# Zero decay at a core's first real token in place of a prefix mask in the RG-LRU recurrence, and another order of the last tanhs and gates of that stage

## The edit

The mask over the 896 prefix columns of U is gone. A scan step is h = A·h + U, so a zero in A at a column drops all that came before it. POOL now multiplies A at the 8 columns 0, 128, ..., 896 by an input of 8 values (zero where the core's real tokens begin) and zeroes A at the column ahead of the sample tokens. It does so once ACT has finished A (`a2`), beside DVE's products. DVE itself writes the initial state into that column of U before the scan. In the last tile ACT does `r_tanh(3)` and copies k0 ahead of its square root; DVE does `r_gate(2)` at the tile's start rather than behind `make_lo` of k0.

```diff
-        PMR = KEA[:, 0:PRE]
+        PMR = KEA[:, 0:DT]
...
             for t in range(DT):
-                pool.wait_ge(S("u_raw"), t + 1)
-                U, A = LRU_U[t % 2], LRU_A[t % 2]
-                link(pool.memset(U[:, LP:XS0], 0.0))
-                pool.tensor_copy(U[:, XS0 - 1:XS0], PV[:, t, V_H0:V_H0 + 1])
-                pool.memset(A[:, LP:XS0], 0.0)
-                link(pool.tensor_tensor(U[:, 0:PRE], U[:, 0:PRE], PMR, MUL))
-                pool.sem_inc(S("u"), 1)
+                pool.wait_ge(S("a2"), t + 1)
+                A = LRU_A[t % 2]
+                starts = A[:, 0:LP:P]
+                link(pool.tensor_tensor(starts, starts, PMR, MUL))
+                link(pool.memset(A[:, XS0 - 1:XS0], 0.0))
+                pool.sem_inc(S("a_set"), 1)
...
                     for i in range(2):
                         make_hi(f"k0.{i}")
+                    r_tanh(3)
+                    copy_out("k0", QK[:, 1, 0:2])
                 act.wait_ge(S("uvar"), t + 1)
...
             lru_gates(DT - 1)
-            copy_out("k0", QK[:, 1, 0:2])
...
-            r_tanh(3)
             for c in range(PT - 1, -1, -1):
                 gate_ln(c)
...
                 A, U, T1, Tq, xc = LRU_A[t % 2], LRU_U[t % 2], lb[6], KEA[:, PRE:PRE + XCW], lb[2 + t % 2]
+                if t == DT - 1:
+                    r_gate(2)
                 dve.wait_ge(S("a2"), t + 1)
...
                 if t == DT - 1:
                     for i in range(2):
                         make_lo(f"k0.{i}")
-                    r_gate(2)
                 dve.wait_ge(S("umul"), t + 1)
                 link(tt(U[:, 0:XCW], U[:, 0:XCW], T1[:, 0:XCW], MUL))
-                dve.sem_inc(S("u_raw"), 1)
+                link(dve.tensor_copy(U[:, XS0 - 1:XS0], PV[:, t, V_H0:V_H0 + 1]))
                 if t == DT - 2:
                     r_gate(1)
-                dve.wait_ge(S("u"), t + 1)
+                dve.wait_ge(S("a_set"), t + 1)
                 link(dve.tensor_tensor_scan(T1[:, 0:XCW], A[:, 0:XCW], U[:, 0:XCW], 0.0, MUL, ADD))
```

More of the change, by code:

```diff
@@ L251 @@
     "wlow": (P, DT, 48), "walpha": (RANK + 1, GH * DK), "wax": (P, DT, P), "pv": (P, DT, NV),
-    "pq": (P, CT, NQ), "gn": (P, 2), "tm": (P, 2, SH), "pmt": (P, PT + 2), "pmr": (P, PRE),
+    "pq": (P, CT, NQ), "gn": (P, 2), "tm": (P, 2, SH), "pmt": (P, PT + 2), "pmr": (P, DT),
     "s_gla": (P, GH, DV), "s_ssd": (P, 512), "memT": (P, DT, M), "kts": (P, DT, M), "vs": (P, 2, D)}
@@ L2279 @@
             xT=np.ascontiguousarray(x.reshape(PT, P, DT, P).transpose(1, 2, 0, 3).reshape(P, DT, PRE)),
-            pmt=pmt, pmr=np.ascontiguousarray(np.broadcast_to(real[None], (P, PRE))),
+            pmt=pmt, pmr=np.ascontiguousarray(np.broadcast_to((np.arange(DT) != NCORES - 1 - c).astype(np.float32)[None], (P, DT))),
             s_gla=np.ascontiguousarray(i["state_gla_S"][0, c].transpose(1, 0, 2)),
```

## The computation

```python
def rg_lru_branch(x_in, gate_in, h0, conv_buf, conv_w, conv_b, wa, ba, wx, bx, lam):
    xc, new_buf = causal_conv(x_in, conv_buf, conv_w, conv_b)
    xb = xc.reshape(b_, l_, LRU_BLOCKS, LRU_BLOCK)
    r = jax.nn.sigmoid(jnp.einsum('blki,kij->blkj', xb, wa).reshape(b_, l_, LRU_WIDTH) + ba)
    i = jax.nn.sigmoid(jnp.einsum('blki,kij->blkj', xb, wx).reshape(b_, l_, LRU_WIDTH) + bx)
    log_a = -LRU_C * r * jax.nn.softplus(-lam)
    a = jnp.exp(log_a)
    u = jnp.sqrt(-jnp.expm1(2.0 * log_a)) * (i * xc)
    a_cum, h_from_zero = lax.associative_scan(_lru_combine, (a, u), axis=1)
    h = a_cum * h0[:, None] + h_from_zero
    return h * jax.nn.gelu(gate_in), h[:, -1], new_buf
```

## Where the time went without the edit

| | |
|---|---|
| time, median of 3 runs | 833.61 us (832.74 to 833.64) |
| the profiled execution's own time | 834.49 us |
| its span (slowest core, core 3) | 833.0 us; the cores lie between 828.3 and 833.0 us |
| PE busy | 806.9 us, 97% of the span |
| DVE, ACT, POOL busy | 46%, 36%, 4% |
| chain that ended last, by engine | PE 92%, DMA 3%, ACT 2%, issue 2%, DVE 1%, POOL 0% |

### One profiled run, no edit

How to read it: one execution, slowest core, us unless ns; L and a number is a source line. 1 busy time by engine, 2 the same in 40 slices (tenths; PEclk the granted TensorE clock), 3 DMA queues, 4 the chain that set the end, 5 groups by cost and what they waited for, 6 DMA issues and landing times.

```text
span 833.0 us, 16101 instructions; the slowest of 8 cores (828.3 to 833.0 us)
## 1 busy us (share of the span) xinstructions
PE 806.9 (97%) x5806; PEld 753.2 (90%) x5806; DVE 385.6 (46%) x649; ACT 297.6 (36%) x540; POOL 29.9 (4%) x60
## 2 busy tenths in 40 slices
PE   3999999999989999999999999999999999999996
PEld 3899999999868988899899999999689989999996
DVE  3885576665464164201357666787352121222111
ACT  6746876866984142112323122222030121100100
POOL 1001101111110000000000000000100000000000
PEclk9999999999989999999999999999999999999999
DMA  8824543234401335224432324334978837888884
GB/s 232 264 76 153 153 139 106 90 112 139 164 27 63 106 124 149 92 102 155 150 114 78 127 77 127 103 114 136 304 247 264 267 102 252 267 278 291 285 272 145
DMA packets 39520, 134.16 MB, mean 161 GB/s; under 512 B 6177, under 2 KB 7201, under 8 KB 38802
## 3 DMA queue, kind: packets, MB, share of 16 engines
q1 hardware_dynamic: 35378, 119.20, 45.1%
q0 software_dynamic: 1520, 8.42, 3.1%
q10 hardware_dynamic: 2544, 5.51, 2.1%
HBM read 127.77 MB, written 5.34 MB: 160 GB/s over the span
## 4 chain that ended last, share of the span: by engine, by line
PE 92%; DMA 3%; ACT 2%; issue 2%; DVE 1%; POOL 0%; DVEq 0%; SPq 0%; ACTq 0%; POOLq 0%
PE PS L643 34%; PE PS L629 22%; PE PS L1172 5%; PE PS L766 5%; PE PS L807 5%; PE PS L688 3%; PE PS L669 3%; DMA W<-wch 2%; PE PS L620 2%; PE PS L719 2%; PE PS L828 2%; PE PS L1131 1%; DMA hX<-xP 1%; PE PS L895 1%; PE PS L775 1%
## 5 line engine op out<-in xcount | busy, mean ns | idle before, releaser
L629 PE MATMUL PS<-Hh,Wh 128*128 128x344 f32 x392 | 126.9, 324 | 0.0
L643 PEld LDWEIGHTS PS<-hO,W 128*128 128x128 f32 x1024 | 121.6, 190 | 4.6 <-issue 3.7
L629 PE MATMUL PS<-Hh,Wl 128*128 128x344 f32 x392 | 125.2, 319 | 0.0
L629 PE MATMUL PS<-Hl,Wh 128*128 128x344 f32 x392 | 125.2, 319 | 0.0
L643 PE MATMUL PS<-hO,W 128*128 128x136 f32 x1024 | 124.4, 280 | 0.0
L643 PE MATMUL PS<-L,W 128*128 128x136 f32 x832 | 97.7, 279 | 0.3 <-DVEq L2134 0.3
L643 PEld LDWEIGHTS PS<-L,W 128*128 128x128 f32 x832 | 96.9, 190 | 0.7 <-issue 0.7
L629 PEld LDWEIGHTS PS<-Hh,Wh 128*128 128x128 f32 x392 | 73.6, 188 | 0.7 <-issue 0.7
L629 PEld LDWEIGHTS PS<-Hl,Wh 128*128 128x128 f32 x392 | 73.7, 188 | 0.0
L629 PEld LDWEIGHTS PS<-Hh,Wl 128*128 128x128 f32 x392 | 73.7, 188 | 0.0
L1188 ACT ACTIVATE L<-PS 128x336 f32<-128x336 f32 (+3 forms) x96 | 31.9, 367 | 57.4 <-PE PS L777 24.4
(11 more groups left out here) (345 smaller groups left out, 1313.1 us busy)
## 6 DMA issues: line engine op xcount, KB each, us to landing
W<-wch SPq DMA_DIRECT2D x211, 512.0 KB, 5.0
hX<-xP SPq DMA_DIRECT2D x8, 516.0 KB, 11.5
XR<-xT ACTq DMA_DIRECT2D x5, 448.0 KB, 4.3
L<-xT ACTq DMA_DIRECT2D x3, 448.0 KB, 3.5
GA<-memT SPq DMA_DIRECT2D x2, 512.0 KB, 18.6
m_scr<-GA POOLq DMA_DIRECT2D x1, 1024.0 KB, 5.8
L<-vs POOLq DMA_DIRECT2D x1, 1024.0 KB, 14.5
HA<-kts POOLq DMA_DIRECT2D x1, 1024.0 KB, 18.2
```

Source lines behind the costliest of these rows:

```text
L629: mm = pe.matmul(bank(f"{name}:{g}")[0:m, 0:n], A[:, k], X[:, k, c0:c0 + n], start=k + p == 0, stop=k == DT - 1 and p == 2)
L643: mm = pe.matmul(bank(job)[:, i * n:(i + 1) * n], raw(u)[:, k], X[:, k], start=k == 0, stop=k == DT - 1)
```

## Timing with the edit

The kernel now needs 0.55% less time.

| | before | after |
|---|---|---|
| time of the kernel, median of 5 runs | 833.15 us | 828.77 us |
| ratio | | 0.9945, 95% interval 0.9931 to 0.996 |
| spans of the 8 cores | 828.3 to 833.0 us | 823.2 to 826.8 us |
| PE's first product to gao, mean of 8 cores | 211.46 us | 211.31 us |
| gao to the first og0 product, mean (range) | 74.24 us (73.99 to 75.02) | 69.06 us (69.04 to 69.08) |

The account below looks back on a forecast made before the run. PE, busy 97% of the span, was taken as the bound, waiting only at the last LRU tile's handover to GLA. Scan 3.1 us plus clock 2.3 us gave 5.4 us off 833.5: 828.2 us, between 826.9 and 830.5.

Parts of the forecast that it names:

- the gain hangs on the scan's start: Last LRU tile's handover to GLA: the chain of waits runs through DVE's product, POOL's mask and DVE's scan; scan 3.1 us sooner.
- the wait of 1.1 us: PE's wait for r_gate(2), whose bank ga4 needs: ends, so PE reaches key tile 5 at 241.9 instead of 243.0.
- The size of the step: Scan starts near 238.1 instead of 241.24, 3.1 us sooner; with the tail still 4.6 us, PE goes on at 242.7.
- the wait left over after the change: PE's wait at key tile 5 for log_gates(6): 0.8 us remains, shorter than the 1.1 us one, so the clock should hold.
- ScalarE's square root: Last tile: ACT's tanh and copy ahead of the root delay it some 0.6 us (estimate), covered by DVE's split of k0.
- The clock, 2.3 us: Key tile 5's 24 products take 5.34 us at clock 0.51, the next such tile 3.05; 2.3 us more, expected to go.
- The step that failed: At PE's handover waits: the remaining 0.8 us is shorter than the 1.1 us wait, so the clock was expected to hold.
- Mask work of the earlier tiles worth nothing: LRU tiles before the last: removing their mask work gains nothing, since PE does not wait there.
- later waits for weights, or ACT's logarithms, take the gain back: Behind the handover: the 5.4 us return as waits, time stays 833.5 us; chance of within 0.2% was 0.08.
- The forecast gain of 5.4 us: Handover to GLA: 3.1 us from the scan's sooner start plus 2.3 us from the clock.

## Afterwards

### Why the forecast of 828.2 us came out, and which of its steps did not hold

The main cause: in the last tile of the LRU stage POOL multiplied 896 prefix columns by a mask between DVE's last product and DVE's scan, 3.3 us from the product's end to the scan's start, and the matrix products of the next stage waited for work that DVE does behind that scan. With the mask taken off this path the scan starts 0.4 us behind the product, and key tile 5, the product that waited, starts 17.6 to 17.7 us after the first gate-logit product in place of 20.8 to 20.9, on all eight cores. The second half of the cause is the clock: behind the shorter wait of 0.7 us its 24 products run at the upper level, 3.09 us, where they took 5.34 on the slowest core before and 4.35 to 4.60 on six of the others. The stretch that holds both, from the first gate-logit product to the first projection behind the key tiles, fell from 74.0 to 75.0 us to 69.1; the kernel from 833.15 to 828.77 us.

Point by point:

- That the gain hangs on the scan's start, and not on the wait of 1.1 us that PE has before it, for a gate product (`r_gate(2)`) on DVE: held. With the zero decay but the old order of tanhs and gates the stretch took 70.1 us in the mean; with the new order but the old mask 74.3, as before (74.2), and the kernel 832.10 and 832.39 us beside 832.18 before. Removing the 1.1 us wait by the order alone only made the next wait longer, 3.6 us, because the scan set its end. With the zero decay in place the order is worth a further 1.1 us in the mean (70.1 to 69.1): 0.3 us on cores whose clock held either way (69.4 to 69.1), as a wait of 0.7 us takes the place of the one of 1.1 us, and the rest by the clock, which fell behind the 1.1 us wait on six of fourteen cores. This is shown for the stretch; for the whole kernel the zero decay with the old order gave one time, 831.19 us, and spans 2.5 us shorter than before in the mean, so how the 4.4 us divide between the two parts is not shown.
- The size of the step, by which the scan and with it key tile 5 come sooner: 3.1 us was forecast, 3.2 measured, and this agreement is in part luck. The forecast left the product's end in its place and put 0.2 us between it and the scan. Counted from the first gate-logit product, the product on DVE ended 0.4 us sooner, as `r_gate(2)` no longer stands between it and the step ahead of it on DVE, the split of the key weights k0, and to the scan it took 0.43 us: two misses that cancel. The line that stood there before (chain of core 3: start, us, what):

```profile
236.44 0.35 DVE RZ L1646
```

- Of the 3.2 us some 2.5 are the mask's path, 0.4 the product's sooner end, and 0.35 a gap that the forecast did not see: before, the last tile's scan started 0.55 us behind the end of the mask, the scans of the other tiles 0.2. With the zero decay in the last tile alone the gap stayed, the wait left over was 1.05 to 1.09 us, and the clock fell behind it on four of six cores. So the wait left over after the change, 0.8 us forecast and 0.70 to 0.74 measured, and the clock that held behind it, hang on a gap whose going was not forecast and whose cause is open.
- ScalarE's square root, which now waits for a tanh and a copy, came 0.5 to 0.6 us later (0.6 forecast) and ended 0.9 us ahead of DVE's split of k0: covered, as forecast.
- The clock, 2.3 us: held on two of the eight cores (2.3 and 2.5 us), one of them the slowest; on the other six its part was 1.5 us (from key tile 5's start to the next key tile's 5.6 us before, 4.1 after). With 24 products filling most of the wait and the mask left in place, the stretch was 1.4 to 2.5 us shorter than with the wait idle, so the loss is the idle time's and separate from the wait.
- The step that failed: the forecast took it from one core that a wait of 1.1 us leaves the clock alone. In that same profiled execution the clock fell behind this wait on four of the eight cores. Core 0 shows it, first in PE's timeline (start, us, and in brackets the wait ahead and what ended it), then in the busy time of a window, the granted clock third from the end:

```profile
235.60 1.95 PE L750 MATMUL PS<-HTA 17*128 17x512 f32 x4 [1.08 <-DVE RZ L1646]
244.45 0.36 PE L766 MATMUL PS<-Wh,Hh 128*128 128x256 f32 x1 [1.28 <-DVEq L1820]
```

```profile
237.00:242.00 5.00, 5.00 (x26) 4.43 (x24) 2.12 (x1) 4.73 (x8) 2.86 (x4) 0.66 0.08 19
```

There key tile 6 took 1.5 us longer, and that was hidden, as the wait for the scan was 1.28 us instead of 2.83. Over before, after and the experiments, waits of 1.05 to 1.13 us were followed by the lower level on 14 of 28 cores, waits of 0.56 to 0.74 us on none of 14, waits of 1.28 to 1.31 us on all 4 and of 2.8 to 3.7 us on all 18. The conclusion that the clock holds behind the 0.7 us wait was right, by less room than the forecast thought. The Trainium skill, page "TensorE: Matmul & The Clock Gate", section "What's actually happening", says that the monitor which sets this clock runs freely and does not restart with a kernel; one and the same wait may then end either way, and the traces agree, with 14 of 28.
- Mask work of the earlier tiles worth nothing: held. From PE's first product to the first gate-logit product it took 211.5 us before and 211.3 after in the mean, with 210.8 to 212.1 on single cores.
- That later waits for weights, or ACT's logarithms, take the gain back: this did not come. PE's waits for weights sum to 3.0 us over the eight cores before and 2.0 after, and behind key tile 5 PE has no new wait up to the first projection.
- What the forecast did not have: about 480 us into the kernel, at 32 products of 8x8, the clock fell on five of eight cores of the changed kernel and on two before, and each such dip costs 1.4 to 1.6 us. That gave 0.6 us back in the mean, of 5.2 gained in the stretch. The dip goes with the clock that held earlier: over all kernels of this case, on cores that were in no long stretch at a lower clock in either place, it came on 16 of 19 where the clock had held in the stretch and on 6 of 27 where it had fallen there. It does not need the zero decay, as it came on all four such cores with the old mask and the filled wait. Why it goes with a held clock stays open. The forecast gain of 5.4 us (833.6 to 828.2) was measured as 4.4.

### What to carry to other kernels

When the matrix engine is busy 97% of the time, look at its few waits, and at each for what sets its end: here it was a helper engine's step between two instructions of a third engine, and only in the last tile; a shorter path to the wait's start was worth nothing while that end stayed. The Trainium skill, page "Perfetto Trace Analysis", section "Optimization Strategies", says the same in general, to work on the engine that blocks the idle matrix engine; here taking POOL's step off the path, with what came with it, let the waiting product start 3.2 us sooner. Add the time at the lower clock behind a wait as a term of its own, and read it on all cores, as one core's trace does not tell what the others do. Then follow the clock to the end of the kernel: here a clock that was kept in one place was more often lost in another.

### What the runs showed of the hardware

- Waits of TensorE of 1.05 to 1.13 us were followed by the lower clock level on 14 of 28 cores; the same instructions on the other cores kept the upper level.
- Without any wait, the clock fell at a run of 32 products of 8x8 on 7 of 16 cores of the kernel before and the changed one. Over all kernels measured here, on cores in no long stretch at a lower clock, it fell there on 16 of 19 where it had held 240 us earlier and on 6 of 27 where it had fallen.
- POOL's product of 8 columns, 128 apart, took 1.27 us, against 2.1 us for 896 adjacent columns: a 112th of the columns took 60% of the time. The two differ in stride too, and no run parts the two.
- One and the same scan on DVE, with what it waits for done, started 0.55 us behind it in the last tile and 0.2 us behind it in the seven tiles ahead, on all eight cores of the kernel before.
